# Input projection in blocks of 128 tokens, set between the units of attention and scan of a hybrid decoder step

## The chip, the core and the metric

The kernel runs on one core of a Trainium2 chip. Its time is the device time of one execution in microseconds (us). Five engines work side by side, each through its own queue in order: TensorE (PE, matrix products), VectorE (DVE), ScalarE (ACT), GpSimd (POOL) and SyncE (SP, which here only issues transfers). They wait for each other on semaphores alone. All data are float32, and a float32 matrix product shows in the trace as two MATMUL records.

## The reference

One layer of a decoder runs for 512 prompt tokens and for 64 sample tokens (8 sequences of 8) of width 1024:

```
[q | k | v | u] = x @ w_in + b_in                  # 1024 -> 4 x 512
att = dilated causal attention, 8 heads of 64      # sample tokens: over a cache of 2048
ssm = Re(C h) + D u, h a complex diagonal scan     # 32 groups of 16 channels, 64 states
z   = gelu(ssm);  s = z * sigmoid(z @ w_glu + b_glu)
h   = LN1(ALPHA*x + concat(rms(att), rms(s)) @ w_out + b_out)
y   = LN2(ALPHA*h + PEER(h) + sigmoid(h @ w_ple_gate) * (p @ w_ple))
```

PEER picks 128 of 16384 single-neuron experts for every token: 8 heads, product keys, 16 experts each. Outputs are also the keys, the values and the scan's last states.

## The kernel before

**Input projection.** 17 pieces in a list `PROJ`: q, k and u by 128 output channels for all 576 tokens (two halves of 288), v by 128 tokens (512 channels). TensorE makes them one after the other into PSUM banks 0 to 3 (lines 643 to 649). VectorE adds the bias to q and v, ScalarE to k and u. Beside this VectorE makes the tables of the scan (`tc`, `ts`, by doubling, lines 1433 to 1474).

**Units and scans.** A unit is one head of one block of 128 query tokens (`qb`, 32 units). Its steps are `scores` (TensorE), `add_bias` (VectorE), `exps` (ScalarE), `turn_probs` (transposes, TensorE), `copy_pt` (ScalarE), `values` (TensorE) and `norm_out` (ScalarE). The scan of one block and a quarter of the channels goes with two units: `ssm_in` (TensorE), `scan` (VectorE: four products, two sums, two scans in time, four products), `ssm_out` and `skip_term`; GpSimd only makes the small carry from block to block (`carried`). Two units with one scan are called a pair below; there are 16, four for each `qb`. `qb` 0 reads one block of keys, `qb` 3 reads four. The engines' programs are written out in one loop over units, in which TensorE and ScalarE work one unit behind or ahead.

**After the loop.** The sample tokens enter the scan (`s_ssm_in`; GpSimd then steps through it), then come gelu and the gate (`z_gelu`, `glu_tile`, `glu_gate`, `glu_product`), the row sums, the output projection `project(b)` for the four prompt blocks, the residual and first norm (`residual`, `normal`). Block 0's first pick of experts (`turn`, `ask`, `match`, `tops`, `cross`, `resolve`, `lay`) stands after `project(1)`, then follow `project(2)`, `project(3)`, `spread_h(0)` and `ask(0, 1)`.

**Experts.** A ring of 8 slots of 1 MB holds gathered rows `[u | v]` of the experts, one row for each of 128 tokens. GpSimd issues 576 gathers (line 610). VectorE takes a dot product for each slot (line 1777), ScalarE turns it into a weight, TensorE adds the weighted row (line 1002) and frees the slot (`slot_free`). All later picks, the sample attention over the cache and the last norms are set between these turns by a written order, `ORDER`, which the change leaves alone. GpSimd starts only when `project(3)` is done (`out_full`), with 6 free slots at first and 2 more after the pick that follows `ask(0, 1)`:

```
            project(3)
            pe.sem_inc(slot_free, RING - 2)
...
            pe.wait_ge(h_ready, QB)
            pe.sem_inc(slot_free, 2)
```

Of the kernel before, what the change touches and what calls it, by code (L numbers as in the profile page):

```python
# [12 lines left out]
U32 = mybir.dt.uint32  # L13
# [4 lines left out]
P = 128  # L18
D = 1024
# [184 lines left out]
def build(nc, A):  # L204
    ctx = ExitStack()
    with ctx:
# [12 lines left out]
        def view(base, at, *dims):  # L219
# [4 lines left out]
            if len(dims) == 3:  # L224
# [7 lines left out]
        cols = sb("cols", [P, 28])  # L232
        ssq = sb("ssq", [P, 2, BLOCKS])
# [10 lines left out]
        mixT = view(E, 0, DC, SEQ)  # L244
        qT = view(E, 4608, CT, TOK)
        kT = view(E, 6912, CT, TOK)
        uT = view(E, 9216, CT, TOK)
        vS = view(E, 11520, BLOCKS, AW)
        zT = view(E, 14080, CT, SEQ)
        vSs = view(E, 4096, AW)  # L250
        qS = view(E, 16384, CT, ST)
        kS = view(E, 16640, CT, ST)
        zS = view(E, 16896, CT, ST)
        alpha_id = view(E, 17152, P)
        Craw = view(E, 17408, SJ, 2, 32)
        Csc = view(E, 18432, SJ, 2, 32)

        hrep = view(E, 0, SG, D)
        hS = view(E, 4608, BLOCKS, D)
        hT = view(E, 9728, DC, P)  # L260
        mixS = view(E, 9728, DC, ST)
        qpT = view(E, 11776, 2, 512)
        sS = view(E, 12800, 2, 4, NKEY)
        ybuf = view(E, 12800, D)
        wsel = view(E, 13824, RING, TG)
        cand = view(E, 14080, 2, 256)
        oh = view(E, 14592, 2 * PK, PK)
        sw = view(E, 14592, 256)
        egall = view(E, 15104, 2, STEPS + 2 * RING)
        keep = [view(E, 17408, D), view(E, 10752, D)]  # L270
        dots = view(E, 17280, 2, HALF)
        gel = view(E, 17288, 2, HALF)
        wts = view(E, 17296, 2, HALF)
        stage = view(E, 17304, 2, HALF).bitcast(U32)
        fold = view(E, 19240, P)
        keysT = view(E, 18432, 2, NKEY)
        tv = view(E, 18688, 4, PK)
        ti = view(E, 18752, 4, PK).bitcast(U32)
        tif = view(E, 18816, 4, PK)
        sc = view(E, 18880, 2, PK)  # L280
        ci = view(E, 18912, 2, PK).bitcast(U32)
        cab = view(E, 18944, 2, 2 * PK).bitcast(U32)
        cabf = view(E, 19008, 2, 2 * PK)
        e12 = view(E, 19072, 2, 2 * PK)
        gx = view(E, 19136, 2, PK)
        gsm = view(E, 19168, 2)
        eg = view(E, 19170, 2, 2 * PK)


        pbias = view(R, 0, NH, SEQ)  # L290
        tc = view(R, 5120, SJ, P)
        ts = view(R, 7168, SJ, P)
        tm = view(R, 9216, SJ, P)
        wt = [view(R, 11264 + 1024 * i, 1024) for i in range(4)]
        rr = [view(R, 11264 + 512 * i, 4, P) for i in range(6)]

        turned = [[view(R, 14336 + 512 * c, 4, P) for c in range(4)],
                  [view(Wf, 8960 + 512 * c, 4, P) for c in range(4)]]
        Cneg = view(Wf, 11008, SJ, 32)
        vrow = view(R, 4096, AW)  # L300
        poolt1 = view(R, 15360, SJ, ST)


        wout = [view(R, 0, DC, 512), view(R, 5120, DC, 512)]
        rows1 = view(R, 9216, 3, D)

        ring = [view(R, 2 * D * ((r + 6) % RING), 2 * D) for r in range(RING)]


        pbuf = view(Wf, 0, 2, SEQ)  # L310
        ptS = view(Wf, 1024, 2, SEQ)
        atok = view(Wf, 2048, 2, AW)
        sg = [view(Wf, 3072, SEQ), view(Wf, 3584, SEQ)]
        glu = view(Wf, 4096, CT, AW)
        sq = view(Wf, 6144, CT, SEQ)
# [303 lines left out]
        def _(pe):  # L619
# [8 lines left out]
            for n, (kind, c) in enumerate(PROJ):  # L628
# [5 lines left out]
                elif c == 0:  # L634
                    pe.wait_ge(in_w[part], 16)
# [1322 lines left out]
```

## Time and profile before

| | before |
|---|---|
| median of 3 runs | 2131.86 us (2128.71 to 2135.64) |
| the profiled execution | 2139.47 us, span 2137.7 us |
| TensorE busy | 1550.9 us, 73% |
| VectorE busy | 1355.2 us, 63% |
| ScalarE, GpSimd busy | 707.8 us, 763.8 us |
| granted TensorE clock, mean | 0.825 |
| moved by DMA | 708.44 MB, 604.02 MB of them by the gathers' queue |

The span is the profiler's, from the first to the last instruction. Busy shares are means over stages of very different kinds, so the stages are looked at one by one. A clock of 1.00 is 2.4 GHz, one of 0.50 is 1.2 GHz.

### The profile page before, as it was taken

What the parts mean: (1) busy time and instruction counts of PE and PEld (TensorE: products, weight loads), DVE (VectorE), ACT (ScalarE), POOL (GpSimd) and SP (SyncE); (2) the same over time, 40 slices, a digit from 0 to 9 for tenths busy, and PEclk for the clock granted to TensorE, in tenths of its full rate; (3) what the DMA queues carried; (4) which work ended last, traced back from release to release, by engine and by line L of the source; (5) the groups of instructions that cost most, each with busy time, mean ns of one, the idle gap of its engine ahead of it and who ended that gap; (6) DMA issues with size and microseconds to landing.
All of it is one profiled execution on the core that took longest, in us unless ns stands there. A gap on an engine that the chain in (4) does not pass through costs nothing.

```text
span 2137.7 us, 22948 instructions
## 1 busy us (share of the span) xinstructions
PE 1550.9 (73%) x7124; PEld 776.9 (36%) x7124; DVE 1355.2 (63%) x3190; ACT 707.8 (33%) x2498; POOL 763.8 (36%) x786
## 2 busy tenths in 40 slices
PE   8987888995765687657469667666595666779774
PEld 6576665553333334334122222222221433233221
DVE  3339973778888878888674444444445577764654
ACT  0012231134444453444343333333232233354432
POOL 0001116334544434444233333333333445453442
PEclk9987777997877778878689988887887867889887
DMA  7010016089999989999999999999999999997996
GB/s 299 1 64 1 1 40 235 0 333 417 396 400 401 401 368 373 397 408 405 400 394 419 422 421 421 421 421 423 422 380 424 422 405 393 362 397 318 388 378 285
DMA packets 100251, 708.44 MB, mean 331 GB/s; under 512 B 10928, under 2 KB 15792, under 8 KB 22064
## 3 DMA queue, kind: packets, MB, share of 16 engines
q0 software_dynamic: 82944, 604.02, 69.7%
q1 hardware_dynamic: 17200, 103.09, 12.1%
q8 instruction: 56, 0.92, 0.2%
q14 instruction: 51, 0.42, 0.1%
HBM read 702.20 MB, written 4.87 MB: 331 GB/s over the span
## 4 chain that ended last, share of the span: by engine, by line
PE 37%; DMA 31%; DVE 18%; issue 7%; ACT 4%; POOL 3%; POOLq 0%; ACTq 0%; SPq 0%; DVEq 0%
DMA R<-d_uv,E 30%; PE bank L1002 13%; DVE R L1777 6%; PE bank L649 4%; PE bank L950 4%; POOL R L610 3%; PE bank L893 3%; PE bank L931 2%; PE bank L979 2%; PE bank L643 2%; DVE E L1706 1%; DVE E L1703 1%; ACT E L1309 1%; DVE E L1707 1%; PE bank L698 1%
## 5 line engine op out<-in xcount | busy, mean ns | idle before, releaser
L1002 PE MATMUL bank<-R,E 128*32 128x512 f32 x2304 | 736.1, 784 | 515.3 <-ACT E L1314 510.4
L610 POOL DMA_INDIRECT R<-d_uv,E x576 | 689.9, 1198 | 1030.1 <-PE bank L1002 571.0
L1777 DVE CUSTOM_DVE_ANT_0 R<-R,E 128x1024 f32<-128x1024 f32 x576 | 692.2, 1223 | 501.2 <-DMA R<-d_uv,E 493.8
L1002 PEld LDWEIGHTS bank<-R,E 128*32 128x32 f32 x2304 | 228.4, 130 | 953.2 <-ACT E L1314 686.5
L1306 ACT ACTIVATE E<-E 128x2 f32<-128x2 f32 x288 | 57.9, 201 | 325.5 <-DVE E L1777 318.4
L1257 ACT CAST E<-E 128x4 uint32<-128x4 f32 (+1 forms) x146 | 27.8, 191 | 404.0 <-DVE E L1777 400.0
L1314 ACT ACTIVATE E<-E 128x32 f32<-128x32 f32 x576 | 153.6, 314 | 9.4
L950 PEld LDWEIGHTS bank<-E,W 128*128 128x128 f32 x1280 | 146.2, 194 | 19.0 <-issue 17.6
L950 PE MATMUL bank<-E,W 128*128 128x128 f32 (+1 forms) x1280 | 149.8, 278 | 1.1 <-ACT E L1216 1.1
L1309 ACT ACTIVATE E<-E 128x1 f32<-128x1 f32 x576 | 138.2, 287 | 10.8
L649 PE MATMUL bank<-E,W 128*128 128x288 f32 x384 | 95.0, 411 | 9.4 <-DMA E<-d_xT 9.4
L1306 ACT ACT_TABLE_LOAD x44 | 56.5, 1283 | 129.9 <-DVE E L1777 125.2
L649 PEld LDWEIGHTS bank<-E,W 128*128 128x128 f32 x384 | 73.7, 193 | 30.6 <-issue 10.1
L756 PE MATMUL bank<-W 128*64 128x512 f32 (+1 forms) x192 | 72.2, 525 | 0.0
L931 PE MATMUL bank<-W,E 128*128 128x512 f32 (+1 forms) x160 | 70.3, 592 | 0.0
L1269 ACT COPY E<-E 32x16 f32<-32x16 f32 (+2 forms) x288 | 60.8, 211 | 8.5 <-DVE E L1716 5.4
L893 PE MATMUL bank<-R,E 128*128 128x512 f32 x128 | 58.1, 616 | 0.0
L1094 ACT ACTIVATE W<-W,small 128x128 f32<-128x128 f32 (+3 forms) x32 | 18.1, 564 | 118.3 <-DVE small L1489 118.3
L698 PE MATMUL bank<-E,W 128*128 128x128 f32 x256 | 48.6, 368 | 5.6 <-DVE R L1518 5.6
L1659 DVE MAX8 E<-E 128x8 f32<-128x128 f32 (+3 forms) x120 | 40.4, 336 | 15.7 <-ACT E L1248 12.9
L698 PEld LDWEIGHTS bank<-E,W 128*128 128x128 f32 x256 | 45.6, 275 | 6.9 <-DVE R L1518 6.7
L1777 DVE DVE_READ_ACCUMULATOR2_ANT E<- 128x1 f32 x576 | 47.0, 82 | 0.0
(297 smaller groups left out, 1664.3 us busy)
## 6 DMA issues: line engine op xcount, KB each, us to landing
W<-d_kc SPq DMA_DIRECT2D x8, 2560.0 KB, 20.2
W<-d_vc SPq DMA_DIRECT2D x8, 2560.0 KB, 13.3
W<-d_w_pq SPq DMA_DIRECT2D x8, 2048.0 KB, 9.6
R<-d_uv,E POOLq DMA_INDIRECT x576
W<-d_w_in SPq DMA_DIRECT2D x3, 2048.0 KB, 15.8
R<-d_w_out SPq DMA_DIRECT2D x2, 2048.0 KB, 8.8
W<-d_w_out SPq DMA_DIRECT2D x2, 2048.0 KB, 12.0
W<-d_w_gate SPq DMA_DIRECT2D x2, 2048.0 KB
```

The source lines that it names most:

```text
L610: pool.indirect_dma_start(ring[r], None, A["uv"], bass.IndirectOffsetOnAxis(ap=stage[:, half, s:s + 1], axis=0),).then_inc(landed[r], 16)
L649: last = mm(bank[:, 2 * (n % 2) + x, 0:WIDE], w[:, k, c * P:c * P + P], xT[:, k, x * WIDE:(x + 1) * WIDE], start=(k == 0), stop=(k == DC - 1))
L698: last = mm(bank[:, 6 + x, j * P:j * P + P], Bt[:, 4 * q + j, x, :], uT[:, q, b * P:b * P + P], start=True, stop=True)
L756: last = mm(bankf[0:ST, n0:n1], qblk[:, b, c, :], kcS[:, c, n0:n1], start=(c == 0), stop=(c == CT - 1))
L893: last = mm(bank[0:m, OUT_BANK[b] + 2 * part + half, :], mixT[:, CT * part + k, t0:t0 + m], wout[half][:, CT * part + k, :], start=(k == 0 ...
L931: last = mm(bank[0:m, to, :], hT[:, k, 0:m], w[:, k, :], start=(k == 0), stop=(k == DC - 1))
L950: last = mm(bank[:, (2, 0)[c % 2], j * P:j * P + m], w[:, k, j * P:j * P + P], hT[:, k, 0:m], start=(k == 0), stop=(k == DC - 1))
L1002: last = mm(acc[p0:p0 + TG, half * 512:half * 512 + 512], wsel[:, r, :], ring[r][:, D + half * 512:D + half * 512 + 512], start=False, sto ...
L1306: f(gel[:, x, two], dots[:, x, two], ACT.Gelu_apprx_tanh).then_inc(gelued, 1)
L1309: last = f(wts[:, x, s:s + 1], gel[:, x, s:s + 1], ACT.Copy, scale=egall[:, 1, column(i, x * HALF + s, 1)])
L1314: f(wsel[:, x * HALF + s, :], fold[:, 0:TG], ACT.Copy, scale=wts[:, x, s:s + 1]).then_inc(diagonal, 1)
L1777: last = nc.vector.tensor_tensor_reduce(ring[r][:, 0:D], ring[r][:, 0:D], hrep[:, js[s], :], 1.0, 0.0, ALU.mult, ALU.add, dots[:, x, s:s + 1])
```

## The change

The list `PROJ` becomes `PIECES`: 128 output channels of q, k, u or v for one block of 128 tokens, 68 in all. The 16 pieces of block 0 are made ahead of the loop in banks 4 to 7. The others stand in the loop (`PIECES_AT`): in pairs 0 to 3 those of block 1, in pairs 4 to 7 of block 2, in pairs 8 to 11 of block 3 and of the sample tokens (192 columns for q, k and u, and one more v piece a pair). They all use bank 3, so each waits until ScalarE has put away the one before (`put_done`). ScalarE puts away all of them, q and v too. The bias of v comes in by a ninth product with one row of ones.

```
+        PIECES = [(kind, c, 0) for kind in "qkuv" for c in range(CT)]
+        PIECES_AT = {}
+        for b in range(1, QB):
+            for c in range(CT):
+                i = 2 * (4 * (b - 1) + c)
+                PIECES_AT[i] = range(len(PIECES), len(PIECES) + 3)
+                PIECES += [("q", c, b), ("k", c, b), ("v", c, b)]
+                last = [("u", c, b)] + ([("v", c, QB)] if b == QB - 1 else [])
+                PIECES_AT[i + 1] = range(len(PIECES), len(PIECES) + len(last))
+                PIECES += last
+        def piece_bank(n):
+            return 4 + n % 4 if n < 4 * CT else 3
...
+                if n >= 4 * CT:
+                    wait_put(pe, n - 1)
...
+                for k in range(DC):
+                    if kind == "v":
+                        last = mm(bank[0:t1 - t0, piece_bank(n), 0:P], xT[:, k, t0:t1], w[:, k, c * P:c * P + P],
+                                  start=(k == 0), stop=False)
+                    else:
+                        last = mm(bank[:, piece_bank(n), 0:t1 - t0], w[:, k, c * P:c * P + P], xT[:, k, t0:t1],
+                                  start=(k == 0), stop=(k == DC - 1))
                 if kind == "v":
+                    last = mm(bank[0:t1 - t0, piece_bank(n), 0:P], one_row[0:1, 0:t1 - t0],
+                              vrow[0:1, c * P:c * P + P], start=False, stop=True)
```

TensorE's and ScalarE's loops; `turn_probs` uses bank 2 alone:

```
             for i in range(len(UNITS) + 3):
+                pieces = list(PIECES_AT.get(i, ()))
+                if i % 2 == 0 and pieces:
+                    piece(pieces[0])
                 if i + 1 < len(UNITS):
                     scores(i + 1)
+                if i % 2 == 0 and pieces:
+                    piece(pieces[1])
                 if i < len(UNITS):
                     turn_probs(i)
                 if 1 <= i <= len(UNITS):
                     values(i - 1)
+                if pieces:
+                    piece(pieces[2 if i % 2 == 0 else 0])
...
+                if i % 2 == 1 and len(pieces) > 1:
+                    piece(pieces[1])
...
             for i in range(len(UNITS) + 3):
+                pieces = list(PIECES_AT.get(i, ()))
+                if 1 <= i <= len(UNITS):
+                    copy_pt(i - 1)
+                if 2 <= i < len(UNITS) + 2:
+                    norm_out(i - 2)
+                if i % 2 == 0:
+                    for n in pieces[0:2]:
+                        put(n)
                 if i < len(UNITS):
                     exps(i)
-                if 2 <= i < len(UNITS) + 2:
-                    norm_out(i - 2)
-                if 1 <= i <= len(UNITS):
-                    copy_pt(i - 1)
+                for n in pieces[2:] if i % 2 == 0 else pieces:
+                    put(n)
+                if i % 2 == 1 and 3 <= i < 2 * (4 * QB - 2) + 3:
+                    set_tm((i - 3) // 2 + 2)
```

In the scan two of the last four products move from VectorE to GpSimd, and the next scan waits for them (`im_turned`); `tm` is filled by ScalarE for each scan (`set_tm`). `ssm_in` reads a quarter of the rows in each product, in four steps, and waits between them:

```
+                if n >= 1:
+                    dve.wait_ge(im_turned, n)
                 tt(t1, re, c_, ALU.mult)
...
+                tt(p_is, im, ts[:, j, :], ALU.mult)
+                tt(p_ic, im, tc[:, j, :], ALU.mult).then_inc(im_turned, 1)
...
+                for step in range(4):
+                    if step:
+                        pe.wait_ge(bu_step, 6 * n + 2 * step)
+                    for x in range(2):
+                        j = (step + x) % 4
+                        r = slice(32 * j, 32 * j + 32)
+                        last = mm(bank[:, 6 + x, j * P:j * P + P], Bt[r, q, x, :], uT[r, q, b * P:b * P + P],
+                                  start=True, stop=True)
+                        last.then_inc(bu_step if step < 3 else bu_full, 1)
```

After the loop: `s_ssm_in` is one step that waits for all of the attention, `z_gelu` comes behind it, `glu_product` waits for all four gate tiles. All tiles in SBUF are laid out anew. `w_out` is loaded when the last piece is made, three parts of `w_pq` only after `project(3)`. GpSimd no longer waits for `out_full`, and TensorE's order is:

```
             project(2)
-            pe.wait_ge(ht_ready, 1)
+            s_ssm_out()
+            pe.wait_ge(sy_full, 1)
+            pe.wait_ge(hs_ready, 4 * QB + 1)
+            pe.sem_inc(slot_free, RING)
             pe.wait_ge(pq_ready, 1)
             pe.wait_ge(s_ready, 1)
+            pe.wait_ge(sy_used, 1)
             project(3)
-            pe.sem_inc(slot_free, RING - 2)
             pe.wait_ge(out_used, 3)
             for x in range(2):
                 spread_h(0, x)
-            s_ssm_out()
             pe.wait_ge(out_used, 4)
             ask(0, 1)
             match(0, 1)
             pe.wait_ge(h_ready, QB)
-            pe.sem_inc(slot_free, 2)
...
             ln_roots(2)
-            act.wait_ge(out_full, QB)
+            ln_roots(3)
+            act.wait_ge(kv_left, 16 * (BLOCKS + 2))
             for x in range(2):
                 spread_h(0, x)
-            ln_roots(3)
```

## Rows read from the trace of the kernel before

**Rows 1.** The page, DMA busy share in 40 equal slices, in tenths.
```profile
DMA  7010016089999989999999999999999999997996
```

**Rows 2.** Windows: busy us (instructions) by engine, granted clock, DMA share, GB/s.
```profile
141.00:317.00 176.00, 143.60 (x1082) 112.54 (x1082) 159.72 (x362) 44.63 (x156) 21.87 (x128) 0.75 0.05 18
225.00:230.00 5.00, 4.50 (x29) 3.23 (x28) 4.56 (x12) 2.10 (x8) 0.47 (x3) 1.00 0.00 0
...
260.00:265.00 5.00, 5.00 (x17) 3.38 (x17) 5.00 (x9) 0.68 (x2) 0.00 (x0) 0.50 0.00 0
...
456.00:2137.00 1681.00, 1152.38 (x5080) 501.53 (x5080) 1080.27 (x2550) 622.05 (x2255) 681.80 (x568) 0.82 0.97 396
```

**Rows 3.** The chain that ended last, 0 to 480 us: start, us, what.
```profile
9.37 63.74 PE bank L649 x256
73.11 34.48 PE bank L643 x80
107.59 31.25 PE bank L649 x128
...
394.17 7.43 PE bank L950 x64
...
403.41 27.47 PE bank L893 x64
430.88 9.32 PE bank L979 x16
...
442.07 9.13 PE bank L950 x64
...
456.07 5.38 PE bank L1002 x16
```

**Rows 4.** TensorE in order of time, a pair of `qb` 2 and what follows.
```profile
249.14 0.55 PE L668 MATMUL bank<-ident,W 128*128 128x128 f32 x3
249.53 0.79 PE L679 MATMUL bank<-E,W 128*128 128x64 f32 x6
250.84 2.05 PE L698 MATMUL bank<-E,W 128*128 128x128 f32 x16 [0.52 <-DVE R L1518]
...
253.83 0.59 PE L659 MATMUL bank<-E 64*128 64x384 f32 x1
...
258.28 0.90 PE L668 MATMUL bank<-ident,W 128*128 128x128 f32 x3 [3.54 <-ACT W L1094]
```

**Rows 5.** VectorE in order of time: tables, two scans, the first pick.
```profile
42.84 0.68 DVE L1433 TENSOR_TENSOR R<-E,sm 128x512 f32<-128x512 f32 x1
...
70.49 0.17 DVE L1474 COPY sm<-sm 128x16 f32<-128x16 f32 x1
...
279.14 0.69 DVE L1543 TENSOR_TENSOR R<-R 128x512 f32<-128x512 f32 x1
...
281.84 0.68 DVE L1515 TENSOR_TENSOR R<-bank,R 128x512 f32<-128x512 f32 x1
...
314.34 0.69 DVE L1543 TENSOR_TENSOR W<-R 128x512 f32<-128x512 f32 x1
...
422.15 0.19 DVE L1716 TENSOR_TENSOR E<-E 128x32 f32<-128x32 f32 x1
```

**Rows 6.** ScalarE in order of time, one exponential and its neighbours.
```profile
305.33 0.72 ACT L1094 ACTIVATE W<-W,small 128x512 f32<-128x512 f32 x1 [8.06 <-DVE small L1489]
...
306.05 0.29 ACT L1111 ACTIVATE W<-bank,small 128x64 f32<-128x64 f32 x1
```

**Rows 7.** GpSimd and VectorE at the same time, after the loop.
```profile
343.88 2.72 DVE L1644 TENSOR_TENSOR W<-W 128x512 f32<-128x512 f32 x1
...
343.38 2.67 POOL L579 TENSOR_TENSOR R<-R,W 128x1024 f32<-128x1024 f32 x1
```

**Rows 8.** GpSimd's gathers, 400 to 480 us.
```profile
432.11 1.56 POOL L610 DMA_INDIRECT R<-d_uv,E  x1 [40.94 <-issue]
...
452.74 0.94 POOL L610 DMA_INDIRECT R<-d_uv,E  x1 [12.84 <-PEq L1037]
```

More of the change, by code:

```diff
@@ L283, in build @@
[L283 to L314, printed above, removed]
@@ new lines, in build @@
+        zS = view(E, 13824, CT, ST)
+        vSs = view(E, 14080, AW)
+        pbias = view(E, 14592, NH, SEQ)
+        ptS = [view(E, 18688, SEQ), view(E, 4608, SEQ)]
+        sq = view(E, 14592, CT, SEQ)
+        sg = view(E, 16640, CT, SEQ)
+        hB = [view(E, D * b, D) for b in range(QB)] + [view(E, 5120, D)]
+        hT = view(E, 4096, DC, P)
+        mixS = view(E, 4096, DC, ST)
+        keep = [view(E, 6144, D), view(E, 7168, D)]
+        qpT = view(E, 8192, 2, 512)
+        hrep = view(E, 9216, SG, D)
@@ new lines, in build @@
+        tc = view(R, 0, SJ, P)
+        ts = view(R, 2048, SJ, P)
+        tm = view(R, 4096, 2, 4, P)
+        Csc = view(R, 5120, SJ, 2, 32)
+        vrow = view(R, 6144, AW)
+        atok = [view(R, 6656, AW), view(R, 7168, AW)]
+        junk = view(R, 7680, AW // 2)
+        one_row = view(R, 7936, P)
+        Bt = view(R, 8192, CT, 2, P)
+        Craw = view(R, 9216, SJ, 2, 32)
+        pbuf = view(R, 9216, 2, SEQ)
+        rr = [view(R, 10240 + 512 * i, 4, P) for i in range(4)]
+        turned = [[view(R, 12288 + 2048 * n + 512 * c, 4, P) for c in range(4)] for n in range(2)]
@@ L453, in _ @@
-            sp.wait_ge(q_kept, 1)
-            sp.wait_ge(k_kept, 1)
-            sp.wait_ge(u_kept, 1)
-            sp.wait_ge(v_kept, 1)
-            sp.wait_ge(y_used, 4 * QB)
-            for b in range(BLOCKS):
-                t0, n = tokens_of(b)
-                load(hS[0:n, b, :], A["x_rows"][t0:t0 + n, :], in_xr)
+            for b in range(QB):
+                rows(b)
+            sp.wait_ge(pt_ready, len(UNITS))
+            load(Craw, A["Ct"], in_ssm)
+            sp.wait_ge(glu_full, CT)
@@ L864, in _ @@
             pe.wait_ge(pt_ready, len(UNITS))
-            s_ssm_in(0)
+            s_ssm_in()
             pe.wait_ge(in_glu, 16)
             pe.wait_ge(z_ready, 1)
-            for c in range(2):
-                glu_tile(c)
-            s_ssm_in(1)
-            for c in range(2, CT):
+            for c in range(CT):
                 glu_tile(c)
```

450 lines of the change are left out of this document (231 added, 219 removed).

## The prediction

> **What bounds the kernel now.** I read the page's slices first, then windows, then the chain, and only then the order of time inside single pairs. In the slices the reader is to see one long full stretch of DMA that starts in the ninth slice [rows 1]: from 456 us to the end DMA is busy 0.97 of the time while TensorE and VectorE are not full [rows 2]. The bytes of that stretch stay as they are, so the end moves by as much as its start does. The question is when the experts begin.
>
> Three stages lie ahead of that. The projection is a plain run of TensorE, 63.74 + 34.48 + 31.25 = 129.5 us from 9.4 to 139 [rows 3]. In the loop (141 to 317) VectorE is busy 159.7 of 176 us, 0.91; TensorE is busy 143.6, but at a mean clock of 0.75, so it holds about 143.6 x 0.75 = 108 us of work at full clock [rows 2]. So some 68 us of TensorE look free there. Then comes a chain with little cover, up to the first expert product at 456.1 [rows 3].
>
> **The change: ahead of the loop.** A product of 128 columns is two records of 7.43/64 = 0.116 us [rows 3]. A piece of q, k or u takes 16 x 0.116 = 1.86 us, one of v with its ninth product 2.09. The 16 pieces of block 0 come to 30.7 us; with the first input and part of the weights to load they end at about 42.5, where 139 stood. VectorE's tables took 42.84 to 70.5 [rows 5]; they no longer wait for the q pieces and lose a fill of some 2 us, so they take 25.7 from the landing of C at about 19 and end at 44.7. With a table load ahead of the first exponential I start the first pair at 46.4, about 95 us earlier than now.
>
> **The loop.** What is taken ahead is put back here. The pieces in the loop are 7.7 us a pair for pairs 0 to 7. For pairs 8 to 11 they are three of 192 columns at 2.7 (each record some 0.17, between the 0.116 of 128 columns and 63.74/256 = 0.249 of 288 [rows 3]) and two of v: 12.4. In all 8 x 7.7 + 4 x 12.4 = 111 us.
> The rest of a pair at full clock, for `qb` 2: transposes 0.39 and values 0.75 a unit, scores 0.65, and `ssm_in` with `ssm_out` 3.0 (250.84 to 253.83) [rows 4], so 6.6; with 0.3 for three more waits in `ssm_in`, 6.9 (5.7 for `qb` 1, 4.5 for `qb` 0). These three waits aren't shown anywhere: at least -1 us a pair (quarter-height products side by side), at most +1. I take +0.3, as TensorE to ScalarE and back costs under 0.1 in each place that I see.
> Now the waits. Bank 3 is alone and ScalarE is in order, so TensorE stands still twice a pair: ahead of `turn_probs` of the even unit for a put and an exponential, and ahead of the odd one for put, copy, norm and exponential, less the scores in between. An exponential of 512 columns takes 0.72 to the next step (305.33 to 306.05), a norm of 64 columns 0.29 with some 0.2 to the next one [rows 6]; a put or a copy is near that, by its 128 to 384 columns. That makes 0.3 + 0.7 = 1.0 and 0.2 + 0.3 + 0.2 + 0.7 - 0.4 = 1.0. With ends of groups I take 2.1 a pair, 2.8 for pairs 8 to 11 with their longer puts.
> So pairs take 7.7 + 4.5 + 2.1 = 14.3, 7.7 + 5.7 + 2.1 = 15.5 and 12.4 + 6.9 + 2.8 = 22.1 us: 4 x (14.3 + 15.5 + 22.1) = 207.6, and 7 for `att_out` at two turns of a block, 214.6. VectorE needs about 10 a pair and is not the bound any more; now TensorE is, up to 46.4 + 214.6 = 261.
> The last four pairs have no pieces. A scan starts at 281.84, 2.0 after the last product of the one before (issued at 279.14, 0.69 long) [rows 5]. VectorE's part falls from 8.4 to 7.2 by two products of 0.6, but the next scan now waits for GpSimd. GpSimd's two products of 512 are bounded by its 2.67 for 1024 [rows 7]: half of that, 1.35 each, at worst the whole. I take 2.9 for both with their starts, so the gap grows from 2.0 to 3.3 and the pair stays at 10.5. Three pitches of 10.5, 1 more at a turn of a block, a first start at 264 and the last scan's 7.2 give 303.7. Now it ends at 314.34 + 0.69 = 315.0 [rows 5]. The loop ends only 11.3 us earlier.
> While GpSimd ran a two-input operation, a VectorE product of 512 took 2.72 where it takes 0.69 [rows 5, 7]. The Trainium skill (SBUF — State Buffer, "SBUF: two separate sides") says that VectorE and GpSimd share one port pair under an exclusive lock, which agrees. In the new scan that falls mostly on time in which VectorE waits anyway.
>
> **After the loop.** The gelu comes behind both copies and the products behind all gate tiles; `ssm_out` waits for GpSimd (+2.9). Against it `s_ssm_in` is not split. I put this at +1 to the first `project`, bounds -3 and +6, since the gate products, slowed by GpSimd until 354 now, find it in short operations.
> `project(3)` now waits for `sy_used`, which VectorE gives after `resolve(0, 0)` (422.15 + 0.2 [rows 5]) and 0.9 us more; now it begins halfway in the 27.47 from 403.41 [rows 3], at 417.1. That is 6.1 later. Then ScalarE does `ln_roots(3)` ahead of the 9.32 us of spreads [rows 3], which waits for `residual(3)`: 2.6 more. So `ask(0, 1)`, its 9.13 us and all that follows come 8.7 later against `project(0)`. Its weights, asked for only at the end of `project(3)`, share DMA with 8 gathers (bound: 0 to +4).
> The early gathers give little: they start some 4 us earlier against `project` and 8 rather than 6 run at once, but 432.11 to 452.74 [rows 8] was already spent on 6 gathers and one part of `w_pq`, and two more parts (4.2 MB, 10.5 us at 396 GB/s [rows 2]) now fall in there. What DMA must still carry when the experts begin is the same: two gathers less, one part of `w_pq` and a block of rows more.
> Sum: -11.3 + 1 + 8.7 = -1.6 us against the profiled 2139.5, that is 2137.9. The median of the runs is 7.6 below the profiled execution, so about 2130.
>
> **Rivals.** (1) The pieces fit better. For: 68 us of TensorE look free, and the waits are built from single steps that may overlap. If a pair saves 1.5 us (waits halved, quarter-height products at half price), 12 pairs give 18: 2112. Against: one bank and an ordered ScalarE. Chance 0.33.
> (2) The clock: slower than before. After a wait of 3.54 us, up to 258.28 [rows 4], TensorE ran at 0.50 in 260 to 265, while 225 to 230, with small gaps, had 1.00 [rows 2]. If the waits in the new pairs or the turns of a block bring it down for a quarter of the 180 us of TensorE work, that costs 45: 2175; for a tenth, 18: 2148. It decides from some 8 us on. Against: no gap I count is above 1.5 us but at two turns. Chance 0.17. The Trainium skill (TensorE: Matmul & The Clock Gate, "A second HAM failure mode: psum-queue depth-cycling") tells of a kernel in which small idles between groups made the clock swing; by that rule this rival holds.
> (3) The tail of the chain is longer: the w_pq load behind the gathers, GpSimd's products at full price (1.35 more each, in four pairs) and the gate stretch add 4 + 6 + 5: 2145. Chance 0.14.
> My forecast, the gain of 95 us given back in the loop and by the pick, has 0.36, with its own range 2122 to 2140.
>
> **How the numbers follow.** 0.3% is 6.4 us, about what a measurement of this kernel can tell from no change. The forecast gives 0.27 same, 0.05 faster and 0.04 slower; rival 1 0.30 faster and 0.03 same; rival 2 0.16 slower and 0.01 same; rival 3 0.12 slower and 0.02 same. Together: 0.35 faster, 0.33 same, 0.32 slower. The range, 2106 to 2156, takes in rival 1 up to 2 us a pair (24 us), rival 3, and rival 2 up to 26/180 = 0.14 of the work; about 0.1 is left out on each side.
>
> **What would show it.** The first scan should start near 47. Pairs should last 14.3, 15.5 and 22.1 us, with TensorE busy 0.85 or more at a clock near 1.00, and with two idle times of about 1 us for ScalarE. The last scan should end near 304. `project(3)` should wait for VectorE's `s_skip_term`, and the first expert product should stand near 454.5. Pairs of 12 us or a first expert product ahead of 445 would prove me wrong on one side; a clock of 0.75 in the loop on the other.

## The result, and the profile after

| | before | after |
|---|---|---|
| median of the runs beside each other | 2130.28 us | 2160.7 us (2156.07 to 2164.72, 4 runs) |
| ratio after / before, 95% interval | | 1.0138 (1.0109 to 1.0168) |
| profiled execution, span | 2139.47, 2137.7 us | 2162.17, 2160.3 us |
| TensorE busy, granted clock | 1550.9 us, 0.825 | 1552.0 us, 0.832 |
| first scan starts | 144.9 us | 53.2 us |
| last scan starts | 306.5 us | 313.0 us |
| `project(0)` starts | 361.7 us | 370.0 us |
| first expert product | 456.1 us | 477.8 us |

The change makes the kernel 1.4% slower. The prediction was 2130 us with a range up to 2156, so it is wrong, and on the slow side. The mean clock over the span, 0.832, lies inside what single executions of the kernel before had (0.823 to 0.837), so a mean over the span says nothing here.

The page's slices of the kernel after, the clock and DMA in tenths (beside [rows 1]):

```profile
PEclk9999956978888777977778989887787877889887
DMA  7000041079999999999999999999999999998996
```

DMA is full from the ninth slice on, as before, but the sixth and seventh slice (270 to 378 us) have a clock of 5 and 6. So the windows come next: the pairs with pieces, two of them, then the last pairs, and the experts (columns as in [rows 2]):

```profile
55.00:267.00 212.00, 184.01 (x1557) 152.10 (x1556) 103.87 (x243) 59.13 (x217) 46.24 (x120) 0.98 0.02 7
141.00:176.00 35.00, 31.35 (x277) 25.77 (x276) 18.31 (x43) 9.48 (x34) 7.71 (x20) 1.00 0.03 9
267.00:313.00 46.00, 44.53 (x237) 29.75 (x237) 28.22 (x67) 15.36 (x45) 11.55 (x30) 0.50 0.54 215
478.00:2160.00 1682.00, 1146.31 (x5080) 500.39 (x5078) 1080.01 (x2548) 621.55 (x2253) 676.19 (x568) 0.82 0.97 396
```

The pairs with pieces ran at 0.98. The last pairs, which hold no pieces, ran at 0.50 while TensorE was busy 44.53 of 46 us. VectorE in order of time says what that means for a pair (the bracket is idle time and what ended it):

```profile
274.53 0.68 DVE L1545 CUSTOM_DVE_ANT_0 R<-bank,E 128x512 f32<-128x512 f32 x1
...
281.18 0.69 DVE L1545 CUSTOM_DVE_ANT_0 R<-bank,E 128x512 f32<-128x512 f32 x1 [5.70 <-PE bank L687]
...
282.29 0.68 DVE L1576 TENSOR_TENSOR R<-bank,R 128x512 f32<-128x512 f32 x1
...
297.29 0.69 DVE L1545 CUSTOM_DVE_ANT_0 R<-bank,E 128x512 f32<-128x512 f32 x1 [6.68 <-PE bank L687]
```

Once in every pair VectorE waits 5.7 to 6.7 us for `scores` (L687), where before it was the engine that set the pace. TensorE in the same stretch has next to no gap:

```profile
284.57 2.07 PE L687 MATMUL bank<-E 64*128 64x512 f32 x2
287.26 1.12 PE L696 MATMUL bank<-ident,R 128*128 128x128 f32 x4 [0.62 <-ACT R L1163]
288.17 1.81 PE L709 MATMUL bank<-E 128*128 128x64 f32 x8
289.91 3.48 PE L733 MATMUL bank<-E,R 32*128 32x128 f32 x16
293.31 1.94 PE L750 MATMUL bank<-R 128*32 128x128 f32 x32
295.18 2.07 PE L687 MATMUL bank<-E 64*128 64x512 f32 x2
```

At half clock a pair of `qb` 3 is two scores, two transposes, two values, `ssm_in` and `ssm_out`: 2 x (2.07 + 1.12 + 1.81) + 3.48 + 1.94 = 15.4 us of TensorE. The pitch from scan to scan was 15.1, 16.1 and 14.6 us. `ssm_in` (L733) now has 32 rows in each product.

The chain that ended last, its long pieces (beside [rows 3]):

```profile
24.71 7.41 PE bank L665 x64
...
370.22 30.51 PE bank L937 x64
402.70 7.43 PE bank L994 x64
431.79 16.79 PE bank L937 x32
453.79 9.39 PE bank L1024 x12
463.18 9.75 PE bank L994 x64
477.80 5.37 PE bank L1047 x16
```

The first expert product comes 477.8 - 456.1 = 21.7 us later than before, and the span is 22.6 us longer. In these two profiles the loss was made ahead of the experts. The medians lie 30.4 us apart, more than the profiles, since the profiled execution of the kernel before was 9.2 us above its median of 2130.28 and that of the kernel after 1.5 above its own.

### The profile page after: what moved, and what is told of

It reads as the page before. It is cut to its first block, busy times and chain, and to the rows that moved or that the text cites. A ratio compares the mean times of both kernels' runs of the same rounds, so it can differ in the third digit from the quotient of the medians.

```text
span 2160.3 us, 24498 instructions
## 1 busy us (share of the span) xinstructions
PE 1552.0 (72%) x7788; PEld 800.9 (37%) x7788; DVE 1322.5 (61%) x3147; ACT 744.0 (34%) x2634; POOL 794.2 (37%) x815
## 4 chain that ended last, share of the span: by engine, by line
PE 39%; DMA 31%; DVE 14%; issue 7%; ACT 5%; POOL 3%; POOLq 0%; SPq 0%; ACTq 0%; DVEq 0%
DMA R<-d_uv,E 30%; PE bank L1047 13%; DVE R L1838 6%; PE bank L665 4%; PE bank L994 4%; POOL R L628 3%; PE bank L975 3%; PE bank L937 2%; PE bank L662 2%; PE bank L1024 2%; PE bank L733 2%; DVE E L1763 1%; DVE E L1766 1%; PE bank L709 1%; DVE E L1767 1%
## 5 line engine op out<-in xcount | busy, mean ns | idle before, releaser
L1047 PE MATMUL bank<-R,E 128*32 128x512 f32 x2304 | 728.4, 783 | 521.8 <-ACT E L1391 513.7
L994 PEld LDWEIGHTS bank<-E,W 128*128 128x128 f32 x1280 | 146.8, 194 | 20.8 <-issue 19.4
L994 PE MATMUL bank<-E,W 128*128 128x128 f32 (+1 forms) x1280 | 150.4, 279 | 1.1 <-ACT E L1293 1.1
L665 PE MATMUL bank<-E,W 128*128 128x128 f32 (+1 forms) x768 | 111.1, 303 | 9.4 <-DMA E<-d_xT 7.0
L582 POOL TENSOR_TENSOR R<-R 128x512 f32<-128x512 f32 x16 | 20.3, 1266 | 258.1 <-DVE R L1603 258.1
L665 PEld LDWEIGHTS bank<-E,W 128*128 128x128 f32 x768 | 102.8, 201 | 16.5 <-issue 8.4
L1545 DVE CUSTOM_DVE_ANT_0 R<-bank,E 128x128 f32<-128x128 f32 (+3 forms) x32 | 15.6, 487 | 99.8 <-PE bank L687 99.8
L937 PE MATMUL bank<-W,E 128*128 128x512 f32 x128 | 61.3, 642 | 5.1 <-DVE E L1693 5.1
L1719 DVE MAX8 E<-E 128x8 f32<-128x128 f32 (+3 forms) x120 | 40.3, 336 | 23.3 <-ACT E L1325 20.5
L975 PEld LDWEIGHTS bank<-W,E 128*128 128x128 f32 (+1 forms) x160 | 28.7, 179 | 40.0 <-issue 40.0
```

The costliest lines, as they stand in the source:

```text
L665: last = mm(bank[:, piece_bank(n), 0:t1 - t0], w[:, k, c * P:c * P + P], xT[:, k, t0:t1], start=(k == 0), stop=(k == DC - 1))
L937: last = mm(bank[0:m, OUT_BANK[b] + 2 * part + half, :], mixT[:, CT * part + k, t0:t0 + m], wout[half][:, CT * part + k, :], start=(k == 0 ...
L975: last = mm(bank[0:m, to, :], hT[:, k, 0:m], w[:, k, :], start=(k == 0), stop=(k == DC - 1))
L994: last = mm(bank[:, (2, 0)[c % 2], j * P:j * P + m], w[:, k, j * P:j * P + P], hT[:, k, 0:m], start=(k == 0), stop=(k == DC - 1))
L1047: last = mm(acc[p0:p0 + TG, half * 512:half * 512 + 512], wsel[:, r, :], ring[r][:, D + half * 512:D + half * 512 + 512], start=False, sto ...
```

## The experiments

Eleven kernels. "Before" in each is the kernel before on the same chip in the same call. The starts are from each kernel's profile. I list the table first and then take the runs by question.

| run | median us | ratio to before (95%) | last scan starts | `project(0)` | first expert product | span less that |
|---|---|---|---|---|---|---|
| before | 2130.28 | | 306.5 | 361.7 | 456.1 | 1681.6 |
| after (the change) | 2160.7 | 1.0138 (1.0109 to 1.0168) | 313.0 | 370.0 | 477.8 | 1682.5 |
| filler_full | 2157.28 | 1.0148 (1.011 to 1.0186) | 321.5 | 379.0 | 484.3 | 1668.7 |
| filler_quarter | 2163.6 | 1.0162 (1.0127 to 1.0198) | 322.4 | 379.1 | 486.8 | 1677.8 |
| before_quarter | 2149.66 | 1.0103 (1.0069 to 1.0138) | 323.3 | 379.0 | 473.8 | 1668.9 |
| tail_before | 2150.18 | 1.0097 (1.006 to 1.0134) | 318.8 | 375.5 | 473.2 | 1676.6 |
| full_height | 2139.06 | 1.0054 (1.0031 to 1.0077) | 301.0 | 358.5 | 463.7 | 1676.0 |
| bt_reload | 2145.54 | 1.0098 (1.0067 to 1.0129) | 307.1 | 363.6 | 470.7 | 1669.7 |
| exps_first | 2131.62 | 1.0012 (0.9989 to 1.0034) | 293.1 | 349.3 | 456.2 | 1677.1 |
| v_late | 2130.24 | 1.003 (0.9999 to 1.0061) | 295.6 | 352.6 | 458.5 | 1670.5 |
| im_on_vector | 2155.12 | 1.0102 (1.006 to 1.0143) | 318.6 | 375.1 | 483.1 | 1670.4 |
| all_three | 2112.05 | 0.989 (0.9855 to 0.9925) | 276.2 | 333.4 | 427.5 | 1684.6 |
| all_four | 2106.42 | 0.9887 (0.9851 to 0.9923) | 271.5 | 326.0 | 422.4 | 1677.0 |

Two scatters are to be kept in mind. The last column is the same work in all rows and runs from 1668.7 to 1684.6 us, in no order with the start. And loops with nearly the same code differ from profile to profile: tail_before has the loop of the changed kernel, line for line, and reaches the last scan 5.8 us later. A single start is placed to some 5 us, no better. But the 5.8 us lie in three places, 1.3 at the first scan, 2.8 from scan 5 to 6 and 1.7 from scan 10 to 11. At the second of them TensorE's clock was still down in tail_before (the 16 records of a piece took 3.48 us at 142.91) and was back in the changed kernel (2.05 us at 140.19). The distances from scan to scan are called pitches below (scans and pairs are counted from 0). The last three pitches are 15.1, 16.1 and 14.6 us in both, and in im_on_vector too. So a difference of some microseconds in these last pitches is more than scatter.

### What holds the clock at half: idle time or the new form of `ssm_in`?

**before_quarter.** The kernel before with the new `ssm_in` alone:

```
-                for x in range(2):
-                    for j in range(4):
-                        last = mm(bank[:, 6 + x, j * P:j * P + P], Bt[:, 4 * q + j, x, :],
-                                  uT[:, q, b * P:b * P + P], start=True, stop=True)
-                last.then_inc(bu_full, 1)
+                for step in range(4):
+                    if step:
+                        pe.wait_ge(bu_step, 6 * n + 2 * step)
+                    for x in range(2):
+                        j = (step + x) % 4
+                        r = slice(32 * j, 32 * j + 32)
+                        last = mm(bank[:, 6 + x, j * P:j * P + P], Bt[r, 4 * q + j, x, :], uT[r, q, b * P:b * P + P],
+                                  start=True, stop=True)
+                        last.then_inc(bu_step if step < 3 else bu_full, 1)
```

> The kernel before with one part of the change alone: ssm_in in quarter height, in four steps with waits between them (the rest of each weight tile is zeros, so the result is the same). Theory A: TensorE's mean clock in 141 to 317 us falls from 0.75 to 0.6 or less and the loop, which VectorE bounded, becomes 5 to 25 us longer. Rival B: the clock stays near 0.75 and the loop within 3 us of before; the total is the same as before within 0.3%.

Measured: 1.03% slower than before, by this part alone, as Theory A has it. The part is two things at once: products over 32 rows, and three waits between them. The windows of its loop, beside the first row of [rows 2]:

```profile
141.00:317.00 176.00, 164.30 (x948) 108.95 (x946) 148.62 (x337) 40.25 (x141) 19.14 (x112) 0.50 0.01 5
```

The kernel issues the same number of products of the same columns (the trace shows fewer records, since this window now holds less of the loop and some are missing): the clock fell from 0.75 to 0.50, TensorE went from 143.6 to 164.3 us busy, and VectorE from 159.7 to 148.6, since it now waits. The last scan starts 16.8 us later. The longer busy time is the slower clock's doing; what the row shows is that the clock stayed down although TensorE stood still for less time than before.

**filler_full, filler_quarter.** The changed kernel with two products of 128 columns more in each unit of the last pairs, over 128 rows or over 32. Their results are not used.

```
+                if 24 <= i < 32:
+                    if i == 24:
+                        wait_put(pe, len(PIECES) - 1)
+                    for _ in range(2):
+                        mm(bank[:, 3, 0:P], kT[0:P, 0, 0:P], kT[0:P, 1, 0:P], start=True, stop=True)
```

> The changed kernel with two extra products of TensorE (128 rows, 128 columns, result unused, bank 3) behind the values of each unit in the last four pairs. Theory A (quarter-height products keep TensorE's clock down: ssm_in now reads 32 rows, and from 266 to 330 us the granted clock stayed at 0.50 although TensorE was busy 0.95 of the time): with more full-height work the clock comes back to 1.00 in the last four pairs; their pitch falls from about 15 us to 10.5 to 12 and the total by 8 to 14 us, although there is 0.9 us more work a pair. Rival B (the clock went down at the gap of 1.75 us and TensorE is simply the bound there): the clock stays at 0.50 and a pair grows by 4 products at half clock, 1.9 us, so the total by about 7 us.

> The same extra products, of the same columns and the same number, with 32 rows only. Theory A: the clock stays at 0.50, a pair grows by up to 1.9 us, the total by up to 7 us. A third theory C (any further busy time brings the clock back, whatever its height): as the full-height filler, 8 to 14 us less than the changed kernel. Rival B: as the full-height filler too, but 7 us more.

Measured: neither median is told apart from the changed kernel's. The last pitches grew to 15.8, 17.4 and 16.5 us with the full height and 16.0, 18.3 and 16.6 with the quarter, which is 0.7 to 2.2 us a pair more, where Rival B had 1.9; the clock of 1.00 and the shorter pairs of Theory A did not come. In 280 to 300 us the clock was 0.59 with the full height, 0.50 with the quarter, and 0.50 in both after that. These are the only two runs that differ in the height alone, and the difference is small: 0.9 us of full-height products a pair, spread out, did not bring the clock back. By themselves they settle nothing on the height.

**full_height.** The changed kernel with `ssm_in` over all 128 rows and no waits between its steps. The rows of the other steps carry values that are not zero, so the scan works on other data. Number and columns of the products are the same.

```
+                for x in range(2):
+                    for j in range(4):
+                        last = mm(bank[:, 6 + x, j * P:j * P + P], Bt[:, q, x, :], uT[:, q, b * P:b * P + P],
+                                  start=True, stop=True)
+                last.then_inc(bu_full, 2)
```

> The changed kernel, but ssm_in's 8 products read all 128 rows at once and have no waits between them; the weights of the rows that should be zero are other channels' here, so the scan's input is another one and only the time counts. Theory A (the quarter-height form keeps the clock down once the pieces are over): in 264 to 320 us the clock comes back, mean 0.7 or more where it was 0.50 to 0.59; the last four pairs take 10.5 to 13 us, not 15; with 0.2 us less a pair ahead of that the total falls by 12 to 20 us. Rival B (after the gap TensorE is the bound and stays at 0.50 by itself): the clock stays at 0.50, the total falls by 3 us at most.

Measured: the ratio falls from 1.0138 to 1.0054. The last three pitches are 11.7, 11.7 and 10.1 us in place of 15.1, 16.1 and 14.6, and the last scan starts 12 us earlier. From 267 us to the last scan the mean clock is 0.84, where the changed kernel has 0.50. That window and 280 to 300 us in this run and, below them, 280 to 300 us in the changed kernel:

```profile
267.00:301.00 34.00, 29.76 (x235) 23.43 (x236) 28.38 (x66) 15.24 (x46) 10.21 (x23) 0.84 0.75 296
280.00:300.00 20.00, 16.11 (x142) 12.09 (x140) 17.63 (x40) 9.60 (x28) 5.43 (x12) 0.91 0.61 252
```

```profile
280.00:300.00 20.00, 19.10 (x95) 12.80 (x94) 12.04 (x30) 6.05 (x18) 3.85 (x10) 0.50 0.57 237
```

VectorE is back at 17.63 of 20 us: it sets the pace again. With before_quarter this is the same edit made in both directions, in two kernels, with the same sign in both. The edit is height and waits together; no run has one without the other. The waits are short. In the chain of the changed kernel they stand as 0.04 us between the four steps:

```profile
58.94 0.47 PE bank L733 x4
59.41 0.04 issue
59.45 0.54 PE bank L733 x4
```

In the pairs with pieces TensorE had these same waits, and idle times of 0.5 to 1.3 us in every pair beside them, at a clock of 0.98. That speaks for the height, but it is an argument and no test.

How the clock fell is in both traces. At the first unit of pair 12 no piece stands between `scores` and the transposes any more, and TensorE waits 1.75 us for an exponential. First the changed kernel, then full_height; four transposes (L696) take 0.66 us at full clock and 1.12 at half:

```profile
266.93 1.12 PE L696 MATMUL bank<-ident,R 128*128 128x128 f32 x4 [1.75 <-ACT R L1163]
```

```profile
267.31 0.66 PE L696 MATMUL bank<-ident,R 128*128 128x128 f32 x4 [1.75 <-ACT R L1159]
...
269.69 1.11 PE L696 MATMUL bank<-ident,R 128*128 128x128 f32 x4
...
278.06 0.66 PE L696 MATMUL bank<-ident,R 128*128 128x128 f32 x4
```

So the clock went down behind the same wait in both kernels. With full-height `ssm_in` it was back by 278 us, fell again behind a wait of 1.57 us (up to 282.77) and was back once more by 289; with the new form it stayed down to the end of the loop. In the changed kernel it had also gone down behind waits of 2.08 us at the turns of a block (up to 132.81 and 208.58) and had come back there within 8 us, with full-height pieces beside the narrow products. In these last pairs the new form is what kept the clock from coming back, not what brought it down.

**bt_reload.** The same for the last three scans only, with zeros in the other rows, so that the output stays what it was. The weights (2 MB) are loaded once the last piece is made, ahead of the other loads that stand there.

```
+                if n >= FULL_FROM:
+                    if n == FULL_FROM:
+                        pe.wait_ge(in_Btf, 16)
+                    for x in range(2):
+                        for j in range(4):
+                            last = mm(bank[:, 6 + x, j * P:j * P + P], Btf[:, 4 * q + j, x, :],
+                                      uT[:, q, b * P:b * P + P], start=True, stop=True)
+                    last.then_inc(bu_full, 2)
+                    return
```

> The changed kernel with the full-height weights of ssm_in (2 MB, zeros outside a quarter, as before the change) loaded into the place of the u weights when the last piece is made; scans 13 to 15 use them. Theory A: from about 285 us on the clock comes back; three pairs save 2 to 4 us each, the total 6 to 10 us. Rival B: within 2 us of the changed kernel.

Measured: 1.0098, the clock 0.82 in 280 to 300 us, last pitches 16.5, 13.2 and 10.1 us. The effect is there, at half the size of full_height: the last scan starts 5.9 us earlier. Scans 12 and before stay as they were, and the first pitch holds a wait of 2.96 us for the 2 MB (TensorE at 276.91).

### What sets the pairs with pieces: waits for ScalarE

**exps_first.** ScalarE takes the exponential of a unit ahead of the second and third block instead of behind them.

```
-                if i % 2 == 0:
-                    for n in pieces[0:2]:
-                        put(n)
+                if i % 2 == 0 and pieces:
+                    put(pieces[0])
                 if i < len(UNITS):
                     exps(i)
-                for n in pieces[2:] if i % 2 == 0 else pieces:
-                    put(n)
+                if i % 2 == 0 and pieces:
+                    put(pieces[1])
+                if i % 2 == 1:
+                    for n in list(PIECES_AT.get(i - 1, ()))[2:] + pieces:
+                        put(n)
```

> The changed kernel with another order on ScalarE: each exponential goes ahead of the put of the piece that TensorE makes before the transposes that need it. My sum of the prediction has 2.1 us of waits a pair for this order. If they are what it says, pairs 0 to 11 get shorter by 1.7 to 1.9 us each, the loop by 20 us, and the total falls by 15 to 22 us. Rival (the waits overlap with something else, or VectorE's scan becomes the bound): less than 8 us.

Measured: the ratio falls to 1.0012, the last scan starts 19.9 us earlier. TensorE in order of time, first in the changed kernel and then here:

```profile
95.91 0.33 PE L696 MATMUL bank<-ident,R 128*128 128x128 f32 x1 [0.84 <-ACT R L1163]
...
99.79 0.33 PE L696 MATMUL bank<-ident,R 128*128 128x128 f32 x1 [0.49 <-ACT R L1163]
...
110.85 0.44 PE L696 MATMUL bank<-ident,R 128*128 128x128 f32 x2 [0.94 <-ACT R L1163]
```

```profile
102.20 0.70 PE L687 MATMUL bank<-E 64*128 64x256 f32 x2
102.82 2.05 PE L665 MATMUL bank<-E,W 128*128 128x128 f32 x16
104.71 0.38 PE L696 MATMUL bank<-ident,R 128*128 128x128 f32 x2
104.93 0.33 PE L709 MATMUL bank<-E 128*128 128x64 f32 x2
```

The wait of the transposes (L696) for the exponential (L1163) is gone. The pitches from scan 1 to scan 5 are 13.3 to 13.9 us where they were 14.7 to 15.6. The last pairs stay as they were (14.2, 16.1 and 14.6 us, clock 0.50 in 280 to 300 us): the order on ScalarE is a cause of its own, beside the clock, and undoing it takes back nearly the whole loss.

**v_late.** The four v pieces of the sample tokens, which nothing in the loop reads, go from pairs 8 to 11 to pairs 12 to 15.

```
-                last = [("u", c, b)] + ([("v", c, QB)] if b == QB - 1 else [])
...
+        for c in range(CT):
+            PIECES_AT[2 * (4 * (QB - 1) + c) + 1] = range(len(PIECES), len(PIECES) + 1)
+            PIECES += [("v", c, QB)]
```

> The changed kernel with the four v pieces of the sample tokens in pairs 12 to 15, not 8 to 11. They are 16 records of 128 rows and 64 columns of weights and one row more each. Theory A: this full-height work, 2.1 us a pair at full clock, helps to keep the clock up where the fillers of 0.9 us did so only for a few us; pairs 8 to 11 lose 2.5 us each and pairs 12 to 15 stay near 15 or less, so the total falls by 8 to 15 us. Rival: the pieces only move, at half clock 4.2 us a pair, and the total rises by 5 us or so.

Measured: 1.003, last scan 17.4 us earlier, more than the expectation had. Of the 17.4 us 12.8 lie in the four pitches from scan 8 to 12, where a piece went out, and 3.1 in the last three (10.3, 15.8 and 16.6 us, though each pair now makes a piece). Full-height products now stand between the quarter-height ones: the clock over 250 to 320 us is 0.72, where exps_first, without them, has 0.52:

```profile
250.00:320.00 70.00, 58.98 (x497) 43.91 (x490) 37.46 (x86) 27.12 (x70) 20.06 (x47) 0.72 0.20 72
```

```profile
250.00:320.00 70.00, 58.12 (x388) 40.38 (x387) 34.75 (x80) 25.42 (x62) 21.46 (x43) 0.52 0.35 138
```

**im_on_vector.** Two products of the imaginary part go back from GpSimd to VectorE.

```
+                tt(p_is, t4, s_, ALU.mult)
+                tt(p_ic, t4, c_, ALU.mult).then_inc(im_turned, 1)
```

> The changed kernel with the two products of the imaginary part back on VectorE, as in the kernel before, two of 0.69 us a pair in place of two of 1.27 us on GpSimd. Theory 1 (VectorE is not what paces the pairs, TensorE and ScalarE are): median within 4 us of the changed kernel (2157 to 2165), last scan starts within 3 us of 313 us. Theory 2 (the turn to GpSimd and back, and VectorE's slower operations beside it, cost the pair over 0.5 us): last scan starts 8 us or more ahead of 313, median 2153 or less. Theory 3 (VectorE was near its limit, 1.4 us more of it a pair show): last scan 10 us or more later, median 2168 or more.

Measured: 2155.12 us, and the last scan starts at 318.6, not at 313. That meets no theory to the letter: the median speaks for a small gain and the start for a small loss, each of the size of the scatter. The interval of the ratio, 1.006 to 1.0143, overlaps that of the change. All its pitches are those of tail_before to 0.1 us, which has the two products on GpSimd. So this part moves nothing in the loop, and Theory 1's reason holds.

### The part behind the loop

**tail_before.** `project(3)` no longer waits for `sy_used`; the last step of the scan's output stands behind it, as in the kernel before, and the spreads stand ahead of `ln_roots(3)`.

```
             project(2)
-            s_ssm_out()
-            pe.wait_ge(sy_full, 1)
...
-            pe.wait_ge(sy_used, 1)
             project(3)
...
+            s_ssm_out()
+            pe.wait_ge(sy_full, 1)
+            pe.sem_inc(slot_free, 4)
             pe.wait_ge(out_used, 4)
```

> The changed kernel with the order of before at the end of the chain: project(3) right behind project(2), the spreads ahead of the last root on ScalarE, s_ssm_out behind them in bank 6; gathers start with 4 free slots after project(2) and get 4 more behind s_ssm_out. The changed kernel has 107.6 us from project(0) to the first expert product, before had 94.2. If the new order alone costs this (wait for sy_used, root ahead of the spreads, a clock that drops in the wait), the distance falls to 94 to 97 and the total by 10 to 13 us. Rival: the three parts of w_pq that now load behind the gathers set the distance; then ask(0, 1) waits for its weights and the distance stays above 103.

Measured: 1.0097. From `project(0)` to the first expert product it is 473.2 - 375.5 = 97.7 us, where the change has 107.8 (94.4 before). The chain shows `project(2)` and `project(3)` in one run from 417.45, and a new wait:

```profile
417.45 27.48 PE bank L937 x64
444.95 13.65 DMA W<-d_w_pq
458.74 9.61 PE bank L994 x64
```

Between them stand the spreads and the last step of the scan's output (L866), so what the load costs is the wait in TensorE's own order, 2.26 us:

```profile
454.54 1.94 PE L866 MATMUL bank<-R 128*32 128x64 f32 x64
458.74 9.60 PE L994 MATMUL bank<-E,W 128*128 128x128 f32 x64 [2.26 <-DMA W<-d_w_pq]
```

The distance of 97.7 us lies between the expected 94 to 97 and the rival's 103: the order is most of the cost, the load a small rest.

### The edits together

**all_three** is exps_first, v_late and tail_before in one; **all_four** has the full-height `ssm_in` for the last three scans too.

> The changed kernel with three edits at once, each of which has been run alone: ScalarE takes its work in another order (exps of a pair ahead of the second and third block), the four blocks whose only use is the last column of v (QB) are made in pairs 12 to 15 and not in pairs 8 to 11, and the part behind the loop stands as in the kernel before (project(2) ahead of the last of the scan's output). Alone they moved the start of the last scan from 313.0 us to 293.1 and to 295.6, and the stretch from project(0) to the first product of the experts from 107.8 us to 97.7. Theory 1 (the time ends with the experts' first product, and that is behind the last pairs and the tail): the gains add in part, last scan starts between 280 and 295 us, first product of the experts between 438 and 448 us, against 456.1 before, and the median is 8 to 18 us below that of the kernel before (2110 to 2121 beside 2129). Theory 2 (the gains are the same one, since TensorE at half clock sets the pace of the pairs once nothing else does): last scan not before 293 us, first product not before 450 us, median 2125 us or more.

> The three edits of the run before this one, and the products of ssm_in in scans 13 to 15 over all 128 rows, from a copy of their weights that holds zeros in the rows of the other steps (2 MB more to load, once the last block is made). Theory 1 (products over 32 rows hold the clock at half in the last pairs): the granted clock between 280 and 320 us is above 0.6 and the median is another 3 to 8 us below that of the run with three edits. Theory 2 (with the late blocks of v between them the last pairs have enough full-height products already, and the 2 MB come out of the time of the experts' weights): median within 3 us of the run with three edits, or above it.

Measured: both are faster than the kernel before by 1.1%. The last scan starts at 276.2, so the two gains in the loop add up almost in full (19.9 + 17.4 = 37.3 of which 36.8 are there), and the first expert product stands at 427.5, ahead of the 438 to 448 expected (as is the last scan, for which it was 280 to 295). That is 28.6 us earlier than before, but the ratio gives 23. The rest lies within the scatter of the experts' stage, which took 1684.6 us in this profile. Four edits are not told from three: the ratios are 0.9887 and 0.989 with nearly the same intervals, so the median of all_four, 5.6 us lower, decides nothing between its two theories, though the last pitches are 10.1, 15.7 and 10.3 in place of 10.3, 15.7 and 11.6. With pieces of v between the scans the clock of all_three was already up in part of the last pairs:

```profile
260.00:280.00 20.00, 18.38 (x159) 12.91 (x155) 14.23 (x34) 8.14 (x24) 4.20 (x12) 0.81 0.00 1
280.00:300.00 20.00, 12.60 (x166) 10.87 (x166) 4.55 (x10) 9.19 (x17) 7.51 (x12) 0.67 0.65 245
```

## Why the prediction was wrong

The forecast first expert product was 454.5; it came at 477.8. By the steps of the sum those 23.3 us are:

**Ahead of the loop, and the pairs with pieces: right within 3.2 us, in part by luck.** A first scan near 47 was 53.2, 6.2 us late. The pitches up to the scan of pair 12 came to 214.0 us where the sum leaves 217: 13.3 to 15.0 for the 14.3 of `qb` 0, 15.6 to 18.0 for 15.5, 22.1 and 22.3 for 22.1 but 17.0 for the last, and 19.4 and 25.9 at two turns of a block. The scan of pair 12 was forecast at 264 and started at 267.2. So a late start and shorter pairs offset each other by 3 us. The waits for ScalarE were there, 0.5 to 1.3 us each where I had put 1.0 twice a pair, and exps_first shows that they come from the order and not from the amount of its work.

**The last four pairs: this is the step that failed.** "The pair stays at 10.5" took VectorE for the bound, as before. Measured were 15.1 + 16.1 + 14.6 = 45.8 us where the sum had 3 x 10.5 + 1 = 32.5: 13.3 of the 23.3 us. Undoing the cause gives about that back: 12 us in full_height, and 16.8 the other way in before_quarter. TensorE became the bound there, since its clock was 0.50 and a pair holds 15.4 us of it at that clock. I had costed the quarter-height, stepwise `ssm_in` only by its time (-1 to +1 us, and in records it is 2.24 us at full clock against 2.05 in [rows 4]), never by what it does to the clock. before_quarter and full_height show that this one edit takes the clock from 0.75 to 0.50 in the one kernel and, over the last pairs, from 0.84 to 0.50 in the other. The rows of before had a warning that I read past: from 260 to 265 us TensorE was busy 5.00 of 5.00 us at 0.50 [rows 2], so it could be busy without a gap and stay at half clock.

**Rival 2 was half right.** It named the clock and two triggers, the waits in the new pairs and the turns of a block. The pairs with pieces have the waits, 0.87 busy, and a clock of 0.98 in the mean. The turns of a block did bring it down, but only for some us (a piece of 16 records took 3.56 us at 133.48 in place of 2.05). The costly fall stands elsewhere, behind the 1.75 us ahead of pair 12, and the rival had no reason for the clock to stay down for the 46 us up to the last scan, with TensorE busy 0.97 of them: that is the new `ssm_in`. The Trainium skill (TensorE: Matmul & The Clock Gate, "A second HAM failure mode: psum-queue depth-cycling") tells of a clock that swings because of small idles between groups of products. The trace agrees in part: the clock of full_height swings behind waits of 1.57 and 1.75 us, while the pairs with pieces kept 0.98 beside idle times of 0.5 to 1.3 us. The same page ("Why this matters for your kernels") says that one product over 32 rows takes as long as one over 128. The trace agrees roughly, with 2.24 against 2.05 us for the 16 records of `ssm_in`, the waits between steps among them; it is the time at one clock, and the clock has to be costed beside it.

**After the loop.** From the end of the last scan (320.3) to `project(0)` (370.2 in the chain) it was 49.9 us, where the sum had 46.9 + 1 = 47.9. From there to the first expert product I had 94.2 + 8.7 = 102.9; it was 477.8 - 370.2 = 107.6. The order of events is as foreseen, TensorE in order of time:

```profile
411.79 13.90 PE L937 MATMUL bank<-W,E 128*128 128x512 f32 x32
425.61 1.10 PE L866 MATMUL bank<-R 128*32 128x64 f32 x64
431.79 16.77 PE L937 MATMUL bank<-W,E 128*128 128x512 f32 x32 [5.08 <-DVE E L1693]
448.50 1.98 PE L1024 MATMUL bank<-E 32*128 32x512 f32 x4
453.79 9.39 PE L1024 MATMUL bank<-E 32*128 32x512 f32 x12 [3.32 <-ACT E L1364]
463.11 9.80 PE L994 MATMUL bank<-E,W 128*128 128x128 f32 x64
```

`project(3)` waits 5.08 us for VectorE's `s_skip_term` (L1693), and then takes 16.8 us in place of 13.9 at a clock of 0.83 behind that wait. The spreads (L1024), with their wait for ScalarE's `ln_roots(3)`, take 5.4 us more than the 9.32 of before, where I had 2.6. Against this the last step of the scan's output, 1.9 us behind the spreads before, is out of the way. These three, 2.9 + 2.8 - 1.9 us, are most of the 4.7. tail_before takes back 10 of the 13.4 us. The load of `w_pq`, bounded by "0 to +4", cost nothing here: `ask` (L994, 463.11) follows the spreads without a wait. It costs 2.26 us in tail_before, once the rest is out of its way.

So 3.2 (start and pairs with pieces) + 13.4 (last pairs, with 0.1 of rounding) + 2.0 + 4.7 = 23.3 us. The rest of the miss against 2130, some 7 us, is mostly that I carried the difference between profile and median of before (7.6) over to a kernel whose profiled execution lay 1.5 above its median (6.1 us), and 0.9 us in the experts' stage.

**The experts: right.** "The end moves by as much as its start does" held within the scatter of 16 us that one work shows from profile to profile.

**GpSimd's products: right.** They took 1.27 us each, near the lower bound of 1.35 and not the upper, with 2.5 us for both; TensorE stood still for nothing of theirs in the pair shown:

```profile
274.69 1.26 POOL L582 TENSOR_TENSOR R<-R 128x512 f32<-128x512 f32 x1 [12.93 <-DVE R L1603]
275.91 1.27 POOL L583 TENSOR_TENSOR R<-R 128x512 f32<-128x512 f32 x1
```

**Open.** Whether it is the 32 rows or the waits between the steps of `ssm_in` that keep the clock down was not separated; the run that would do it is `ssm_in` over 128 rows with the waits left in. Full-height work between narrow products did not bring the clock back in filler_full (0.9 us a pair) and did in part in v_late (a piece of v, about 2.3 us at full clock, from 255.55 to 257.80); nothing between was run. The experts' scatter was not traced to a cause.

## What to carry to other kernels

Here `ssm_in` over a quarter of the rows, in steps, cost TensorE nearly the same time and, once the clock had fallen, half the clock; where an edit makes products narrower, work out the pair once at 1.2 GHz, and if that is longer than the engine that now sets the pace takes, count it as a case of its own. When work is put between the units of a loop that has room on one engine, look at the order on the engine that hands the results back: here the same pieces with another order on ScalarE were worth 20 us. And put pieces that nothing waits for where the stretch is thinnest; with the old order behind the loop these turned a loss of 1.4% into a gain of 1.1%.

## What the runs showed of the hardware

With 128 products over 32 rows in steps in place of 128 over all rows the clock stood at 0.50 with TensorE busy 164.3 of 176 us, where it had been 0.75 with 143.6 busy. In the changed kernel and in full_height it went down behind the same wait of 1.75 us; with the full-height `ssm_in` it was back some 10 us later, with the other it stayed down. Two products of 128 columns a unit, at full height, lifted one window from 0.50 to 0.59 and no more. VectorE's operation at 274.53, which reads one input from PSUM, kept its 0.68 us beside GpSimd's 1.26 us product at 274.69, where one with both inputs in SBUF had taken 2.72 beside GpSimd [rows 7].
